# Routed experts: output accumulated in PSUM, half-array scatter, and the next job's gather in two halves

## What was changed

The four scatter products become half-array products: each reads only the 64 partitions that hold its columns, with `tile_position` (0, 0) or (64, 0). They accumulate over all jobs in banks 4 to 7, which begin with the bias rows; VectorE's adds to `acc` are gone. `swt` holds the selection twice side by side, so two transposes make `cab` where four did. The down product goes to bank 2, the second half of the transposes to bank 0. The next job's gather is cut in two halves, one ahead of the transposes and one behind. ScalarE copies the gathered tokens between the two sigmoids. After the loop the norm reads the banks directly.

```diff
-ROW_BANK = (6, 7, 0, 1)
-BIAS_BANK = (2, 4, 5, 6)
+OUT_BANK = 4
...
-        swt = zT[:, 0:2 * 192]
+        swt = zT[:, 0:NT * P]
...
                 act.activation(gus[:, 0:512], B[0][:, :], ACT.Copy).then_inc(s["gu_a"], 1)
-                act.wait_ge(s["gat"], j + 2)
-                act.activation(xg, B[3][:, :], ACT.Copy).then_inc(s["xg_a"], 1)
                 for q in range(2):
                     act.wait_ge(s["g_rdy"], 2 * j + q + 1)
                     act.activation(ts[:, q * 256:(q + 1) * 256], tg[:, q * 256:(q + 1) * 256], ACT.Sigmoid, scale=ALPHA).then_inc(s["sg_rdy"], 1)
+                    if q == 0:
+                        act.wait_ge(s["gat"], j + 2)
+                        act.activation(xg, B[3][:, :], ACT.Copy).then_inc(s["xg_a"], 1)
                 act.wait_ge(s["ctr"], j + 2)
-                act.activation(cab, B[3][:, :], ACT.Copy).then_inc(s["c_a"], 1)
+                act.activation(cab, B[3][:, 0:NT * P], ACT.Copy).then_inc(s["c_a"], 1)
                 act.wait_ge(used[UPE - 1], j + 1)
-                act.activation(ysb, B[4][:, :], ACT.Copy).then_inc(s["y_a"], 1)
+                act.activation(ysb, B[2][:, :], ACT.Copy).then_inc(s["y_a"], 1)
...
+            for i in range(2 * NT):
+                act.wait_ge(s["sc"], i + 1)
+                act.activation(qkv[:, i * 512:(i + 1) * 512], B[OUT_BANK + i][:, :], ACT.Square,
+                               accum_out=ssum[:, 8 + i:9 + i]).then_inc(s["fss"], 1)
...
-                    bt = B[(2, 5)[q]][:, :].rearrange("p (c x) -> p c x", c=4)
+                    bt = B[(2, 0)[q]][:, :].rearrange("p (c x) -> p c x", c=4)
...
-                    for i in (2 * q, 2 * q + 1):
-                        dve.wait_ge(s["sc"], 4 * j + i + 1)
-                        dve.wait_ge(s["accd"], 4 * j + i + 4)
-                        a = acc[:, i * 512:(i + 1) * 512]
-                        v.tensor_tensor(a, a, B[ROW_BANK[i]][:, :], ALU.add).then_inc(s["accd"], 1)
...
+            def gained(i):
+                dve.wait_ge(s["fss"], i + 1)
+                chain(v.tensor_tensor(gv[0][:, i * 512:(i + 1) * 512], B[OUT_BANK + i][:, :], GF[:, (i % 2) * 512:(i % 2 + 1) * 512], ALU.mult))
...
+                    pe.matmul(B[OUT_BANK + 2 * t + n][:, :], ffn[:, S + t * P:S + (t + 1) * P], bdn[:, n * 512:(n + 1) * 512], start=True, stop=False)
+
+            def gather(part):
+
+                for c in range(4 * part, 4 * part + 4):
...
+            def scatter(i, last=False):
+
+                h = slice(64 * (i % 2), 64 * (i % 2) + 64)
+                return pe.matmul(B[OUT_BANK + i][:, :], cab[h, (i // 2) * P:(i // 2 + 1) * P], ysb[h, :], start=False, stop=last,
+                                 tile_position=(64 * (i % 2), 0))
...
-                pe.wait_ge(s["accd"], 4 * j + 4)
                 for u in range(GU_UNITS):
...
-                gather()
+                gather(0)
                 for q in range(2):
                     if q == 0:
                         pe.wait_ge(s["gu_a"], j + 2)
-                        pe.wait_ge(s["act_v"], 2 * j + 2)
+                        pe.wait_ge(s["y_a"], j + 1)
                     else:
                         pe.wait_ge(s["gu_v"], j + 2)
                     for c in range(4):
-                        ins = pe.transpose(B[(2, 5)[q]][:, c * P:(c + 1) * P], gus[:, (4 * q + c) * P:(4 * q + c + 1) * P], ident)
+                        ins = pe.transpose(B[(2, 0)[q]][:, c * P:(c + 1) * P], gus[:, (4 * q + c) * P:(4 * q + c + 1) * P], ident)
                     ins.then_inc(s["trn"], 1)
 
-                pe.wait_ge(s["y_a"], j + 1)
-                pe.wait_ge(s["c_a"], j + 1)
-                for i in range(4):
-                    pe.matmul(B[ROW_BANK[i]][:, :], cab[:, i * P:(i + 1) * P], ysb, start=True, stop=True).then_inc(s["sc"], 1)
+                gather(1)
+                for i in range(2 * NT):
+                    scatter(i)
 
                 pe.wait_ge(s["selw"], j + 1)
                 pe.wait_ge(s["xg_a"], j + 2)
                 for t in range(NT):
-                    for half in range(2):
-                        ins = pe.transpose(B[3][:, (2 * t + half) * P:(2 * t + half + 1) * P],
-                                           swt[:, t * 192 + 64 - 64 * half:t * 192 + 192 - 64 * half], ident)
+                    ins = pe.transpose(B[3][:, t * P:(t + 1) * P], swt[:, t * P:(t + 1) * P], ident)
                 ins.then_inc(s["ctr"], 1)
...
-                        ins = pe.matmul(B[4][64 * half:64 * half + 64, :], actT[:, f * SLOTS:(f + 1) * SLOTS],
+                        ins = pe.matmul(B[2][64 * half:64 * half + 64, :], actT[:, f * SLOTS:(f + 1) * SLOTS],
...
```

More of the change, by code:

```diff
@@ L190, in build @@
         hb = qkv[:, :].bitcast(BF16).rearrange("p (s t d) -> p s t d", s=3, t=NT)
-        acc = gv[0]
         ffn = gv[1]
@@ L194, in build @@
         ysb = ffn[:, 1024:1536]
-        cab = ffn[:, 1536:2048]
+        cab = ffn[:, 1536:1536 + NT * P]
         xg = oT[:, 0:512]
@@ L214, in build @@
             pt_a ob_ps ob_a mod_a mod_v ya_ps ya_v mix_ps mix_a mix_q xss hss hb0 xsr x1 h2 hb1 h2t_ps h2t lg_ps lg_v ex_a
-            sel_v pos_ps pos_v cnt_v jt_ps oh_v job_ps tab_v y0_ps zero_b selg gat xg_a gu_a gu_v
-            trn g_rdy sg_rdy act_v ctr c_a y_a sc accd fss fsr fgain fo out_d vch ach scratch_dead bgu_in
+            sel_v pos_ps pos_v cnt_v jt_ps oh_v job_ps tab_v zero_b selg gat xg_a gu_a gu_v
+            trn g_rdy sg_rdy act_v ctr c_a y_a sc fss fsr fo out_d vch ach scratch_dead bgu_in
             const2_in selw ktv""".split()
@@ L600, in _ @@
                     act.activation(ts[:, q * 256:(q + 1) * 256], tg[:, q * 256:(q + 1) * 256], ACT.Sigmoid, scale=ALPHA).then_inc(s["sg_rdy"], 1)
+                    if q == 0:
+                        act.wait_ge(s["gat"], j + 2)
+                        act.activation(xg, B[3][:, :], ACT.Copy).then_inc(s["xg_a"], 1)
                 act.wait_ge(s["ctr"], j + 2)
-                act.activation(cab, B[3][:, :], ACT.Copy).then_inc(s["c_a"], 1)
+                act.activation(cab, B[3][:, 0:NT * P], ACT.Copy).then_inc(s["c_a"], 1)
                 act.wait_ge(used[UPE - 1], j + 1)
-                act.activation(ysb, B[4][:, :], ACT.Copy).then_inc(s["y_a"], 1)
+                act.activation(ysb, B[2][:, :], ACT.Copy).then_inc(s["y_a"], 1)
             act.activation(mstat[:, 0:1], const("ones")[:, 0:1], ACT.Sqrt).then_inc(s["ach"], 1)
[L608 to L611, removed]
+            for i in range(2 * NT):
+                act.wait_ge(s["sc"], i + 1)
+                act.activation(qkv[:, i * 512:(i + 1) * 512], B[OUT_BANK + i][:, :], ACT.Square,
+                               accum_out=ssum[:, 8 + i:9 + i]).then_inc(s["fss"], 1)
             act.wait_ge(s["fsr"], 1)
-            act.activation(rsc[:, 8:10], ssum[:, 10:12], ACT.Sqrt).then_inc(s["fss"], 1)
+            act.activation(rsc[:, 8:10], ssum[:, 14:16], ACT.Sqrt).then_inc(s["fss"], 1)
         @block.vector
@@ L1089, in _ @@
             slot_row = const("slot")
+            slot_twice = slot_row.rearrange("p (a x) -> p a x", a=1).broadcast_to([P, 2, SLOTS])
             settle()
@@ L1104, in _ @@
             dve.sem_inc(s["act_v"], 2)
-            dve.sem_inc(s["accd"], 4)
-            chain(v.memset(swt, 0.0))
             chain(v.memset(ysb, 0.0))
             v.memset(cab, 0.0).then_inc(s["cnt_v"], 1)
-            dve.wait_ge(s["y0_ps"], 1)
-            dve.wait_ge(s["h2t_ps"], 4)
-            for i in range(4):
-                chain(v.tensor_copy(acc[:, i * 512:(i + 1) * 512], B[BIAS_BANK[i]][:, :]))
             dve.wait_ge(s["tab_v"], 1)
@@ L1118, in _ @@
             before_loop = done[0]
-            PER = 12
+            PER = 10
             with dve.Fori(0, J) as j:
@@ L1140, in _ @@
                 for t in range(NT):
-                    ins = v.tensor_scalar(swt[:, t * 192 + SLOTS:t * 192 + 2 * SLOTS], slot_row, posj[:, bass.ds(j + t * JC, 1)],
-                                          posj[:, bass.ds(j + (2 + t) * JC, 1)], ALU.is_equal, ALU.mult)
+                    ins = v.tensor_scalar(swt[:, t * P:(t + 1) * P].rearrange("p (a x) -> p a x", a=2), slot_twice,
+                                          posj[:, bass.ds(j + t * JC, 1)], posj[:, bass.ds(j + (2 + t) * JC, 1)], ALU.is_equal, ALU.mult)
                     if t == 0:
@@ L1166, in _, with settle_end @@
                     v.tensor_tensor(actT[:, q * 256:(q + 1) * 256], uq, sq, ALU.mult).then_inc(s["act_v"], 1)
-                    for i in (2 * q, 2 * q + 1):
-                        dve.wait_ge(s["sc"], 4 * j + i + 1)
-                        dve.wait_ge(s["accd"], 4 * j + i + 4)
-                        a = acc[:, i * 512:(i + 1) * 512]
-                        v.tensor_tensor(a, a, B[ROW_BANK[i]][:, :], ALU.add).then_inc(s["accd"], 1)
[L1173 to L1186, removed]
+                assert done[0] == PER
+            done[0] = 0
+            def settle_end():
```

(35 more changed lines are left out.)

## The program it belongs to

```python
logits = (x @ w_router) + b_router
top_val, top_idx = lax.top_k(logits, TOP_K)          # TOP_K = 4 of 32
top_w = jax.nn.softmax(top_val, axis=-1)
...
def expert_block(args):                               # rows of one expert
    tok, e = args
    gu = x[tok] @ w_gu[e] + b_gu[e]                   # 1024 -> 2048
    gate = jnp.minimum(gu[:, :D_FF], SWIGLU_LIMIT)
    up = jnp.clip(gu[:, D_FF:], -SWIGLU_LIMIT, SWIGLU_LIMIT)
    act = (up + 1) * gate * jax.nn.sigmoid(SWIGLU_ALPHA * gate)
    return act @ w_down[e] + b_down[e]                # 1024 -> 1024
...
y_rows = y_rows.reshape(n_rows, D) * row_w[:, None]
out = jax.ops.segment_sum(y_rows, row_tok, num_segments=T)
...
x = x + gate_f * rmsnorm(moe_out, g_post_ffn)
```

## Baseline

| what | value |
|---|---|
| time, median of 3 runs | 1396.25 us |
| the profiled execution's own span | 1393.0 us |
| TensorE busy | 1351.6 us, 97% |
| TensorE weight load busy (overlaps) | 695.0 us, 50% |
| VectorE busy | 523.1 us, 38% |
| ScalarE busy | 304.6 us, 22% |
| DMA, mean over the span | 336 GB/s, 468.63 MB |
| L1613, gate and up matmuls from `ring` | x1792, 391.8 us, 592 ns each |
| L1633, scatter matmuls | x296, 133.2 us, 592 ns each |
| L1172, adds to `acc` on VectorE | x148, 101.1 us, 683 ns each |
| L595, ScalarE copy of bank 0 | x37, 22.1 us, 597 ns each |
| chain of work that ended last, shares | PE 87%, SPq 6%, DMA 4% |

### One profiled run, no edit

The page is one execution under the profiler, slowest core; times in us unless marked ns, Lnnn a source line. Parts: engine busy times, 40 slices in busy tenths (PEclk is TensorE's granted clock), DMA queues, the critical chain, the costliest instruction groups (busy, mean ns, idle before and its releaser), DMA issues.

```text
span 1393.0 us, 21722 instructions
## 1 busy us (share of the span) xinstructions
PE 1351.6 (97%) x8036; PEld 695.0 (50%) x8037; DVE 523.1 (38%) x1252; ACT 304.6 (22%) x467; POOL 9.3 (1%) x20
## 2 busy tenths in 40 slices
PE   4999999999999999999999999999999999999996
PEld 2788888878644334334433433443343344334332
DVE  1386996243624223322422332242233224223324
ACT  1242003402212212121221221222122122212212
POOL 0010000000000000000000000000000000000000
PEclk9899999999899999999999999999999999999999
DMA  9765568095499999899997999269997999999995
GB/s 311 246 219 178 182 215 298 31 339 201 173 402 416 416 418 418 325 416 418 418 417 318 418 416 418 98 244 410 418 418 316 385 418 417 417 418 419 418 418 214
DMA packets 130702, 468.63 MB, mean 336 GB/s; under 512 B 8800, under 2 KB 61168, under 8 KB 97776
## 3 DMA queue, kind: packets, MB, share of 16 engines
q1 hardware_dynamic: 127408, 460.39, 83.8%
q0 software_dynamic: 1648, 6.60, 1.3%
q10 hardware_dynamic: 1616, 1.23, 0.3%
HBM read 467.13 MB, written 1.05 MB: 336 GB/s over the span
## 4 chain that ended last, share of the span: by engine, by line
PE 87%; SPq 6%; DMA 4%; DVE 1%; issue 1%; ACT 0%; DVEq 0%; ACTq 0%
PE bank L1613 33%; PE bank L1650 17%; PE bank L1201 11%; PE bank L1633 8%; SPq L307 6%; PE bank L1587 4%; PE bank L1627 2%; PE bank L1520 2%; DMA ring<-in_w_ada 2%; PE bank L1486 2%; DMA ring<-in_w_gu 2%; PE bank L1639 1%; PE bank L1383 1%; PE bank L1395 1%; PE bank L1393 1%
## 5 line engine op out<-in xcount | busy, mean ns | idle before, releaser
L1613 PE MATMUL bank<-ring,oT 128*64 128x512 f32 x1792 | 391.8, 592 | 2.4 <-DMA ring<-in_w_gu 2.2
L1613 PEld LDWEIGHTS bank<-ring,oT 128*64 128x64 f32 x1792 | 128.3, 137 | 259.7 <-issue 253.3
L1147 DVE COPY gates<-bank 128x512 f32<-128x512 f32 x37 | 25.6, 691 | 602.7 <-PE bank L1613 602.7
L1650 PE MATMUL bank<-ring,oT 128*64 128x512 f32 x928 | 205.5, 595 | 0.0
L1201 PE MATMUL bank<-hT,ring 128*128 128x256 f32 x640 | 142.7, 380 | 0.6 <-PE bank L1201 0.6
L1633 PE MATMUL bank<-gates 128*128 128x512 f32 x296 | 133.2, 592 | 0.0
L1201 PEld LDWEIGHTS bank<-hT,ring 128*128 128x128 f32 x640 | 120.3, 190 | 19.7 <-issue 4.1
L1650 PEld LDWEIGHTS bank<-ring,oT 128*64 128x64 f32 x928 | 64.1, 137 | 120.8 <-issue 120.8
L595 ACT ACTIVATE gates<-bank 128x512 f32<-128x512 f32 x37 | 22.1, 597 | 443.7 <-PE bank L1613 443.7
L1172 DVE TENSOR_TENSOR gates<-gates,bank 128x512 f32<-128x512 f32 x148 | 101.1, 683 | 2.6
L1633 PEld LDWEIGHTS bank<-gates 128*128 128x128 f32 x296 | 53.4, 190 | 53.1 <-issue 53.1
(11 more groups left out here) (319 smaller groups left out, 1138.4 us busy)
## 6 DMA issues: line engine op xcount, KB each, us to landing
ring<-in_w_gu SPq DMA_DIRECT2D x192, 1024.0 KB, 14.9
ring<-in_w_down SPq DMA_DIRECT2D x96, 1024.0 KB, 19.1
mod<-in_w_gu SPq DMA_DIRECT2D x32, 1024.0 KB, 17.4
ring<-in_w_ada SPq DMA_DIRECT2D x24, 1024.0 KB, 7.8
ring<-in_w_in SPq DMA_DIRECT2D x22, 1024.0 KB, 9.3
hT<-in_w_gu SPq DMA_DIRECT2D x16, 1024.0 KB, 15.5
rows<-in_w_gu SPq DMA_DIRECT2D x16, 1024.0 KB, 16.3
mod<-in_w_down SPq DMA_DIRECT2D x16, 1024.0 KB, 18.6
```

The costliest lines, as they stand in the source:

```text
L1613: ins = pe.matmul(B[n][64 * half:64 * half + 64, :], xg[:, u * SLOTS:(u + 1) * SLOTS], w[:, half * F + n * 512:half * F + (n + 1) * 512], ...
L1650: ins = pe.matmul(B[4][64 * half:64 * half + 64, :], actT[:, f * SLOTS:(f + 1) * SLOTS], w[:, (f % 2) * D + half * 512:(f % 2) * D + (half ...
```

## Expected

TensorE's jobs set the loop's pace, with weight transfers at 418 GB/s limiting the payout. Lost rest of 44 us, 3 us at the last landing and 1 us in scatter and tail: 1396 - 48, about 1349 us, range 1342 to 1361.

## Timing with the edit

New time over old: 0.9723, so faster.

The changed kernel takes 1357.16 us (median of 4 runs, 1355.90 to 1358.82) against 1396.16 us for the kernel before: ratio 0.9723, 95% interval 0.971 to 0.9736, faster by 39 us. The execution profiled after has a span of 1353.9 us, the one before 1393.0 us.

A forecast was written before the change was run, and what follows sets the result against it.

The forecast's parts named there:

- TensorE sets the pace of the loop: Expert loop: TensorE takes 27.04 us per job from gather to gather without a gap; weights are a second limit close behind.
- Products on different halves of the partitions (row tiles) run in pairs: Half-array scatter: row tiles pair as the gate product's column tiles do, so eight instructions take 1.75 us.
- A job loses 1.7 us: Each job in the expert loop gets 1.7 us shorter on TensorE, 63 us over 37 jobs.
- wait for the copies of banks 0 and 1: In each job, half a gather no longer hides these copies, which gives back 0.1 to 0.3 us.
- 3.60 and 0.60 us for scatter and transposes: Time of each 27.04 us job held by the scatter and by the transposes behind it, before the change.
- VectorE's adds to the sum were off the path: In the kernel before, VectorE's adds were off the path; no size was given.
- only the rest that they lose is paid out, 44 us: Weight transfers cannot outrun 418 GB/s; their rest in the loop falls from 67 to 23 us, moving the end 44 us.
- The first two experts with two jobs: In the loop, the first two double jobs find no full ring, as transfers fall 4.8 us behind per expert, not 3.1.
- the cluster of experts with several jobs near 870 us: Near 870 to 930 us the transfers still rest for about 22 us, at the next cluster for about 1.
- The end: TensorE waits for every unit and finishes within 2 us of the last landing, not 5; shorter last scatter and tail give 1.

## Afterwards

### Why the prediction was right, and where its sum was off

The main cause of the 39 us is the half-array scatter. Its four products, of which two use the upper and two the lower 64 partitions, run on the two halves of the array at once. With the full-array scatter and its four transposes put back, and all the rest of the change kept, the kernel took 1400.0 us; with the half-array scatter and its two transposes alone put into the kernel before, 1357.69 us, against 1357.16 for the whole change and 1396.16 before it. By the timeline the scatter gives 1.53 us per job of this and the two transposes fewer 0.16. That the gain is overlap is shown by a kernel with only the two products of one half: its scatter takes 1.91 us, exactly as long as with all four.

Point by point:

- **TensorE sets the pace of the loop.** Right. With a quarter of all bytes left out of the transfers (351 MB instead of 469), the kernel before still took 1389.95 us, 6 us less.
- **Products on different halves of the partitions (row tiles) run in pairs, as the gate product's do on the two halves of the columns.** Right. The scatter fell from 3.44 to 1.91 us per job, start to start, where 1.75 had been forecast. With only the two products of one half left in, it took 1.91 us too. The Trainium skill, page "TensorEngine Tiling (Array Packing)", section "Key Properties", says that tiles operate independently and that a change of the tiling mode drains the engine. The trace agrees with the first. For the second no run separates a drain; four slots of 0.43 us are 1.72, and 0.19 us are left over. With the full-array scatter put back into the changed kernel 0.09 us are left over as well (3.52 us where eight slots are 3.43), so an estimate for entering and leaving the half-array shape is 0.1 us.
- **A job loses 1.7 us.** It lost 1.52 (27.04 to 25.52). Mis-sized by the 0.16 of the scatter above; the transposes gave 0.16 instead of 0.27. The shortened gather gave no wait for the copies of banks 0 and 1: the cut cost 0.15 us as two shorter runs of products instead. The forecast also named 3.60 and 0.60 us for scatter and transposes, which are the lengths of the groups with their overlap; from start to start they held 3.44 and 0.53, and its 1.7 comes out only with the 3.44.
- **VectorE's adds to the sum were off the path.** Right for the kernel before, and nearly so with the short scatter: with the adds kept and the half-array scatter put in, the time was the same within its interval (1357.69 us), but in 9 of the first 36 jobs the down product took 7.00 us instead of 6.92.
- **The transfers of the weights run at their limit but for stretches in which the ring is full and they rest; only the rest that they lose is paid out, 44 us.** The mechanism was right, its size was the term that was off: the rest shrank by 34 us (68.5 to 34.2; the forecast had 67 to 23). The first two experts with two jobs no longer let the transfers rest, as forecast, but the cluster of experts with several jobs near 870 us kept 31 us of rest instead of 22 (DMA share 0.49 of a full 1.02 over 60 us), and the next 2.5 instead of 1. The trace shows what makes up the difference. The payout is fixed at the last moment at which all places of the ring are full, since from there on the transfers run without a pause (417 to 418 GB/s over 280 us). That moment is 26 jobs into the loop: 26 x 1.52 = 39.5 us, less 1.6 us that the loop starts later, less 3.4 us in which TensorE had already waited for weights, near 540 and 720 us, gives 34.5; measured, the restart of the transfers came 34.5 us earlier (1080.36 to 1045.84). The forecast's 44 is what 26 jobs at its 1.7 us make, though it was reached from the slices of rest; the smaller gain per job, the later start and the waits are the 9.5 us that it had too much. Of the 16.7 us that the 11 jobs behind that moment gained, 14.2 were spent waiting for weights; the rest is the last job's own 1.5 and the 1.0 below. The lighter load of weights shows it from the other side: with it the two kernels lie 55.9 us apart, not 39.
- **The loop's start, 1.6 us later.** Not in the prediction. The gather now comes ahead of the bias products and waits for its selection, 0.96 us (the wait on L1094), and the bias products, which once filled that time, follow it. The wait is the smaller part. In the profiled execution the granted clock behind it fell to 0.50, the 1.2 GHz level (0.50 from 372 to 374 us), and the first gather and the bias products took 6.67 us; in the profile of the changed kernel with its gather in one piece, with the same 0.96 us of wait, the clock stayed at 1.00 and they took 5.00. From the last products of the job table (L1572 before, L1565 after) to the loop it took 6.55 us before, 7.22 with the wait alone, and 8.88 with the wait and the lower clock; 0.75 us of this comes back, since this execution reached those products earlier.
- **The end.** Forecast were 3 us less behind the last landing, as TensorE would wait for every unit, and 1 us in the tail. In the last job TensorE waits for six of the eight gate and up units and for none of the down units, because gather, transposes and scatter stand in between; so the last job behind its last gate unit is shorter by 1.5 us, the job's own gain. The tail gave 2.0: one scatter of 1.99 us instead of 3.69, squares and gains read from the banks.

Added up: 34.5 to the restart, 1.0 between the restart and the last gate unit (not explained), 1.5 and 2.0 make 39.0, in place of 44 + 3 + 1 = 48 (1348 us, put as 1349). The measured 1357.16 us lies in the range of 1342 to 1361; at the end 3 + 1 stood for 1.0 + 1.5 + 2.0, which nearly cancels and is partly luck.

### What to carry to other kernels

Where half of a contraction is zeros, give each product the 64 partitions that it needs and put products on different halves into different banks: four such products took 1.91 us here where they had taken 3.44. A faster engine does not turn its whole gain into time when a transfer at its limit runs beside it: count the gain only up to the last point at which the transfers wait for a free place, here 26 of 37 jobs, and subtract the waits that the faster engine meets before it. And run the suspected part alone in the old kernel as well as taking it alone out of the new one; here both said that the half-array scatter, with its transposes, was worth the 39 us and all the other edits together nothing that the times show.

### What the runs showed of the hardware

- Each half-array instruction takes as long as a full-array one (0.43 us from start to start at a granted clock of 1.00, 128x512 or 64x512 in float32); only the other half's work comes on top for nothing.
- Two neighbours on the same half of the array cost nothing extra, in a run of four products (even numbers on one half, odd ones on the other): 1.92 us in the order 0, 2, 1, 3 and 1.91 in the order 0, 1, 2, 3. The work of the two halves was paired although the program did not alternate, so over this distance the halves did not wait for each other in program order. The Trainium skill, page "TensorE: Matmul & The Clock Gate", section "The mechanism", says that matmuls start and end strictly in program order; each product is two instructions, so by that rule the order 0, 2, 1, 3 would take seven slots of 0.43 us and even 0, 1, 2, 3 five, 3.0 and 2.2 us by an estimate. Here the measurement decides.
- The DMA engines held 417 (before) and 418 GB/s (after) for 280 us on end and in no run more than 420 over a slice of 33 to 35 us. That was the limit of the last 11 of the 37 jobs: with a quarter of the bytes left out the gain came out whole (55.9 us).
- After 0.96 us without work on TensorE, with 0.50 us of idle time shortly before, the granted clock fell to 0.50 (1.2 GHz) in three of six profiled kernels with that same wait and stayed at 1.00 (2.4 GHz) in the other three. At 0.50 the weight loads of the bias products started 0.85 us apart instead of 0.43, and the stretch took 1.7 us longer. What decides between the two is not shown.
